# Output projection of a decoder layer in two halves of row tiles, all of w_o held, and the second norm taken up by row groups

## The chip, the cores and the metric

One Trainium2 chip, all 8 cores. Each core runs the same program on its own rows (1024 prompt rows and 128 sample rows, and 128 more prompt rows ahead of them for the window); no core waits for another. The metric is the device time of the slowest core in microseconds. Before: median 2091.23 us of 3 runs (2091.14 to 2091.29). Five engines work side by side: PE (TensorE, matrix products and transposes), DVE (VectorE), ACT (ScalarE), POOL (GpSimd) and SP (SyncE). In this kernel POOL and SP mostly issue DMAs.

## The reference

One decoder layer. What matters here is its second half:

```
z = rms_norm(x, g_mix) @ w_in             # also: short conv, windowed attention
merged = sigmoid(gate_c) * y_conv + sigmoid(gate_a) * y_attn
h  = x + merged @ w_o                     # output projection, 2048 x 2048
hn = rms_norm(h, g_ffn)                   # second norm
h  = h + (silu(hn @ w_gate) * (hn @ w_up)) @ w_down      # D_FF = 5632
y  = rms_norm(h, g_final)

def rms_norm(x, g):                       # over the 2048 of a row
    return x * rsqrt(mean(x * x) + 1e-6) * g
```

The matrix products take bf16 and sum in float32.

## The kernel before

A core has 1152 rows, nine row tiles of 128 (i = 0 to 8). A product is done in groups of 16 matmuls (K = 2048 in chunks of 128), each group filling one of the 8 PSUM banks; all of them go through the helper `group`, so their line is L480. Every engine runs its own instruction list in the written order, and semaphores tie the lists together (`wait_ge` ahead of an instruction, `then_inc` behind it).

The stages in order are: first norm; input projections with attention and conv; the merge (48 steps of four products, from about 510 to 884 us, DVE sums at L1246 to L1251 writing `mergedT`); the output projection; the second norm; then 11 blocks of gate and up (`gu`) and down (`dn`), PHASES giving their order (gu 0, gu 1, dn 0, gu 2, dn 1, ...); last the final norm.

Weights come through six slots of 1 MB, `wslots` (bf16, converted from float32 on the way), filled by POOL in the order of the table `loads`: load n goes to slot n % 6 and waits until the use of load n - 6 is over, which is what the table's semaphore and count say. The output projection needs eight such loads (column block nb = 0 to 3, two halves of K each).

The output projection is PE's loop over nb and, inside, over the nine row tiles: 36 groups, bank g % 8. DVE adds each to the residual in `h_acc` (L1260); the rows of x come into `h_acc` by nine SP loads (L358) issued when the last merge product is done, with g_ffn behind them on the same queue (L361).

The second norm starts when all 36 groups are added. For each row tile ACT squares and sums the 2048 columns (L970) and takes the root (L972), DVE takes the reciprocal (L1264) and scales the rows into `hn_b` (L1272), PE transposes them in 16 steps into two banks (L780), and ACT (L976) and DVE (L1277) copy one bank each to `hnT`. Two `hn_b` buffers and two pairs of banks let neighbouring tiles overlap. PE starts gu 0 only when all of `hnT` is there. `hnT` lies at the address of `mergedT`. In gu, for each of four column parts mi and three row groups (512, 512, 128 rows), PE does a gate group and an up group; ACT applies silu (L994), DVE multiplies (L1301).

Of the kernel before, what the change touches and what calls it, by code (L numbers as in the profile page):

```python
# [8 lines left out]
F32 = mybir.dt.float32  # L9
# [40 lines left out]
def build():  # L50
# [41 lines left out]
    with stack:  # L92
# [130 lines left out]
        loads += [(1, p_wo, (n // 2 + 1) * 9) for n in range(8)]  # L223
# [36 lines left out]
        m_sq, m_rs, m_xb, m_tp, m_ev0, m_ev1 = (sem("m_" + n) for n in ("sq", "rs", "xb", "tp", "ev0", "ev1"))  # L260
        a_gu, v_gu, v_dn = sem("a_gu"), sem("v_gu"), sem("v_dn")
# [5 lines left out]

        NT2 = 36 * (NJ - 2)
        bank_read = []
        for kind, j in PHASES[:-2]:  # L270
            for n in range(12 if kind == "gu" else 36):
                if kind == "gu":
                    bank_read += [(a_gu, 12 * j + n + 1), (v_gu, 12 * j + n + 1)]
                else:
                    bank_read.append((v_dn, 36 * j + n + 1))
        bank_read += [(v_dn, NT2 + n + 1) for n in range(36)]

# [28 lines left out]

        def v3(ap):
            return ap.rearrange("p (s t) -> p s t", t=8)

        gate_bank, down_bank, n = [], [], 0  # L310
        for kind, j in PHASES[:-1]:
            if kind == "gu":
                gate_bank += [(n + 2 * i) % 8 for i in range(12)]
                n += 24
            else:
                down_bank += [(n + i) % 8 for i in range(36)]
                n += 36
# [5 lines left out]
        def _(e):  # L323
# [56 lines left out]
        def _(e):  # L380
# [89 lines left out]
        def _(e):  # L470
# [300 lines left out]

            e.wait_ge(v_wo, 36)
            for i in range(9):
                e.wait_ge(m_xb, i + 1)
                if i >= 2:
                    e.wait_ge(m_ev0, i - 1)
                    e.wait_ge(m_ev1, i - 1)
                for c in range(KC):
                    o = bank16((i % 2) * 2 + c // 8)[:, (c % 8) * 128:(c % 8 + 1) * 128]
                    ins = e.transpose(out=o, in_=hn_b[i % 2][:, c * 128:(c + 1) * 128], identity=ident_b)  # L780
# [643 lines left out]
```

## Time and profile before

| | |
|---|---|
| median of 3 runs | 2091.23 us |
| the profiled execution, slowest core | 2089.55 us |
| span of its trace (core 2, first to last instruction) | 2088.0 us |
| spans of the 8 cores | 2077.4 to 2088.0 us |
| mean granted PE clock, by core | 0.982 to 0.985 |
| PE busy | 1947.5 us, 93% of the span |
| DVE, ACT, POOL busy | 734.1, 363.0, 175.9 us |

Unless a core is named, rows are those of core 2, the slowest. Times are us from the start of its span. "Idle before" stands in brackets behind an instruction, with what ended it. The granted clock is a share of 2.4 GHz: 1.00 is 2.4 GHz and 0.50 is 1.2 GHz. Busy PE time includes the fill of its pipeline, so that mean ns of one matmul is more than the step from one to the next.

### The profile page before, as it was taken

The page shows a single profiled execution, that of the slowest core. Times are in us where ns is not written, and L with a number is a line of the kernel's source. Part 1 is how long each engine was busy: PE and PEld are TensorE (multiplying, and loading weights), DVE is VectorE, ACT ScalarE, POOL GpSimd, SP SyncE. Part 2 cuts the span into 40 slices and gives each one's busy share as a digit, 9 for nine tenths or more (in the row PEclk, how much of TensorE's full clock was granted, in tenths as well). Part 3 has the DMA queues.
Part 4 walks back from the last instruction along what each step waited for, and adds up shares of the span by engine and source line. Part 5 has one row for each costly group of instructions (what it writes and reads, how often), then busy time and mean ns, then how long its engine had stood idle before and what let it go on. Part 6 is the DMA issues. An engine that isn't in the chain of part 4 may idle for free.

```text
span 2088.0 us, 31583 instructions; the slowest of 8 cores (2077.4 to 2088.0 us)
## 1 busy us (share of the span) xinstructions
PE 1947.5 (93%) x12520; PEld 1021.6 (49%) x12520; DVE 734.1 (35%) x1416; ACT 363.0 (17%) x815; POOL 175.9 (8%) x192
## 2 busy tenths in 40 slices
PE   2599996799999999989799999999999999999998
PEld 2465554455555555534445454545454454545453
DVE  3424565564122222211511415151432415052427
ACT  2315443342111111100411000000000000000023
POOL 3100022201000000100000000000010000000000
PEclk9999998899999999999799999999999999999999
DMA  9727243456366555496633736354563745354424
GB/s 215 135 37 125 37 51 44 49 65 77 51 74 74 61 61 61 65 264 80 76 48 56 101 51 81 51 81 47 75 79 52 92 59 83 41 82 51 71 61 162
DMA packets 210312, 163.20 MB, mean 78 GB/s; under 512 B 15540, under 2 KB 194422, under 8 KB 206264
## 3 DMA queue, kind: packets, MB, share of 16 engines
q0 software_dynamic: 200448, 123.74, 47.1%
q1 hardware_dynamic: 9720, 37.43, 5.6%
q8 instruction: 103, 1.69, 0.3%
q14 instruction: 41, 0.34, 0.1%
HBM read 274.79 MB, written 14.03 MB: 138 GB/s over the span
## 4 chain that ended last, share of the span: by engine, by line
PE 86%; DMA 5%; DVE 4%; issue 3%; ACT 2%; SPq 0%; POOL 0%; DVEq 0%; ACTq 0%; POOLq 0%
PE psum L480 76%; PE psum L567 7%; DMA arena<-w_o 2%; DMA arena<-ck 1%; DMA arena<-x_ext 1%; DVE arena L1055 1%; DVE arena L1272 1%; ACT arena L918 1%; DMA arena<-hsel 1%; ACT arena L911 1%; PE psum L640 1%; PE psum L513 1%; PE psum L651 1%; PE psum L623 0%; DVE arena L1187 0%
## 5 line engine op out<-in xcount | busy, mean ns | idle before, releaser
L480 PE MATMUL psum<-arena 128*128 128x512 bf16 (+3 forms) x9744 | 1611.8, 328 | 8.2 <-DMA arena<-w_o 5.8
L480 PEld LDWEIGHTS psum<-arena 128*128 128x128 bf16 x9744 | 825.5, 98 | 792.7 <-issue 18.0
L1301 DVE TENSOR_TENSOR arena<-arena,psum 128x512 bf16<-128x512 f32 x132 | 73.2, 554 | 612.4 <-PE psum L480 612.4
L1307 DVE TENSOR_TENSOR arena<-arena,psum 128x512 f32<-128x512 f32 x360 | 246.5, 687 | 75.0 <-PE psum L480 74.3
L567 PE MATMUL psum<-arena 128*128 128x512 bf16 x1024 | 240.1, 383 | 0.0
L994 ACT ACTIVATE arena<-psum 128x512 f32<-128x512 f32 x132 | 64.8, 491 | 896.1 <-PE psum L480 896.1
L567 PEld LDWEIGHTS psum<-arena 128*128 128x128 bf16 x1024 | 96.8, 99 | 99.9 <-issue 3.3
L1246 DVE TENSOR_TENSOR arena<-arena,psum 128x512 f32<-128x512 f32 (+1 forms) x48 | 26.6, 554 | 251.6 <-PE psum L480 251.6
L963 ACT ACTIVATE arena<-psum 128x512 f32<-128x512 f32 (+1 forms) x96 | 47.2, 491 | 322.0 <-PE psum L480 321.3
L389 POOL DMA_DIRECT2D arena<-w_g x22 | 25.2, 1147 | 690.6 <-PE psum L480 690.6
L389 POOL DMA_DIRECT2D arena<-w_in x38 | 39.5, 1046 | 493.6 <-PE psum L480 373.3
L911 ACT ACTIVATE arena<-arena 128x256 f32<-128x256 f32 x128 | 63.8, 499 | 81.7 <-DVE arena L1173 81.4
L513 PE MATMUL psum<-arena 128*128 128x128 bf16 x160 | 18.7, 310 | 62.9 <-DVE arena L1055 62.9
L1167 DVE TENSOR_TENSOR arena<-psum,arena 128x512 f32<-128x512 f32 x64 | 44.2, 690 | 92.7 <-PE psum L623 77.5
L1260 DVE TENSOR_TENSOR arena<-arena,psum 128x512 f32<-128x512 f32 x36 | 24.8, 688 | 108.5 <-PE psum L480 74.5
L513 PEld LDWEIGHTS psum<-arena 128*128 128x128 bf16 x160 | 16.3, 145 | 63.4 <-issue 63.4
L1173 DVE TENSOR_REDUCE arena<-arena 128x2 f32<-128x512 f32 x64 | 43.9, 685 | 2.1
L389 POOL DMA_DIRECT2D arena<-w_d x22 | 16.5, 749 | 311.2 <-PE psum L480 311.2
L1187 DVE TENSOR_SCALAR arena<-arena 128x255 bf16<-128x255 f32 x128 | 40.6, 361 | 0.2 <-DVE arena L1179 0.2
L1249 DVE TENSOR_TENSOR arena<-arena,psum 128x512 f32<-128x512 f32 (+1 forms) x48 | 26.6, 554 | 36.9 <-PE psum L480 36.9
L640 PE MATMUL psum<-arena 128*128 128x128 bf16 x256 | 24.7, 218 | 14.6 <-ACT arena L918 14.5
L970 ACT ACTIVATE arena<-arena 128x2048 bf16<-128x2048 f32 x9 | 17.1, 1902 | 108.1 <-DVE arena L1260 108.1
(133 smaller groups left out, 749.1 us busy)
## 6 DMA issues: line engine op xcount, KB each, us to landing
arena<-w_in POOLq DMA_DIRECT2D x22, 1024.0 KB, 20.2
arena<-w_g POOLq DMA_DIRECT2D x22, 1024.0 KB, 13.3
arena<-w_u POOLq DMA_DIRECT2D x22, 1024.0 KB, 17.7
arena<-w_d POOLq DMA_DIRECT2D x22, 1024.0 KB, 8.8
arena<-x_ext SPq DMA_DIRECT2D x19, 1024.0 KB, 10.5
arena<-w_in POOLq DMA_DIRECT2D x16, 768.0 KB, 12.0
arena<-w_o POOLq DMA_DIRECT2D x8, 1024.0 KB, 31.9
y<-arena SPq DMA_DIRECT2D x8, 1024.0 KB, 4.0
```

The lines of the kernel that those rows point to most:

```text
L389: e.dma_start(out=t[:, 0:nk * ncols].rearrange("p (k n) -> p k n", k=nk), in_=src[r0:r0 + nk * 128, c0:c0 + ncols].rearrange("(k p) n -> p ...
L480: ins = e.matmul(out, lhsT=l, rhs=r, start=(k == 0), stop=(k == last))
L513: ins = e.transpose(out=o, in_=xn_b[i % 2][:, c * 128:(c + 1) * 128], identity=ident_b)
L567: ins = e.matmul(out, lhsT=l, rhs=r, start=(k == 0), stop=(k == 15))
L640: ins = e.transpose(out=bank16(5)[:, c0:c0 + 128], in_=pbs[s % 2][:, u, kk * 128:(kk + 1) * 128], identity=ident_b)
L911: e.activation(out=sb, in_=sb, func=AF.Exp, bias=stat[:, st + u:st + u + 1], accum_out=stat[:, st + 2 + u:st + 3 + u]).then_inc(a_e, 1)
L963: e.activation(out=sg[(it % 2) * 2 + j][:, 0:n], in_=bank((it % 2) * 4 + j)[:, 0:n], func=AF.Sigmoid).then_inc(a_mg, 1)
L994: e.activation(out=sgl[it % NSG][:, 0:n], in_=bank(gate_bank[it])[:, 0:n], func=AF.Silu).then_inc(a_gu, 1)
L1167: e.tensor_tensor(out=sbs[s % 3], in0=bank(3 + s % 2), in1=bias_p[:, s // 8 * 2:s // 8 * 2 + 2, :].rearrange("p u k -> p (u k)"), op=ALU.a ...
L1173: e.tensor_reduce(out=stat[:, st:st + 2], in_=sbs[s % 3].rearrange("p (u k) -> p u k", u=2), axis=AX.X, op=ALU.max, negate=True).then_inc( ...
L1301: e.tensor_tensor(out=guT[j % 2][:, mi, r0:r0 + n], in0=sgl[it % NSG][:, 0:n], in1=bank(gate_bank[it] + 1)[:, 0:n], op=ALU.mult).then_inc( ...
L1307: e.tensor_tensor(out=hs, in0=hs, in1=bank(down_bank[g]), op=ALU.add).then_inc(v_dn, 1)
```

## The change

All of w_o is held at once. Six of its eight loads use the slots; two (loads 3 and 4, the second half of nb = 1 and the first of nb = 2) go to two buffers of their own, `wo_x`, and are issued first, after the merge stage's last loads. The 36 groups are done in the order WO_ORDER: all four column blocks of row tiles 0 to 4 (20 groups), then all four of tiles 5 to 8 (16 groups). The first groups wait only for the merge steps that wrote their rows.

Each column block of a row is squared and summed by itself as it is added (ACT), a short DVE sum joins the four, and root, reciprocal and scaling follow tile by tile. The transposes of tiles 0 to 4 stand on PE behind groups 23, 25, 27, 29 and 31, those of tile 5 behind group 35, and those of tiles 6, 7, 8 behind the first three gate and up pairs of gu 0. A turn takes two banks from the one sequence of banks that all groups use. gu 0 goes by row group first (four column parts of rows 0 to 511, then of 512 to 1023, then the last 128), so it waits for four row tiles, then eight, then nine. g_ffn is loaded between the fifth and sixth tile of x. The weight slots of gu 0 are given back at 20 and 24 products of gu 0 (before: 12 and 24).

```diff
-        hn_b = [at(KB(112) + i * 4096, [D], BF16) for i in range(2)]
-        hjunk = at(KB(120), [D], BF16)
-        guT = [at(KB(112) + i * 9216, [4, TR], BF16) for i in range(2)]
+        wo_x = [at(KB(128) + i * 8192, [4096], BF16) for i in range(2)]
+        hn_b = [at(KB(72), [D], BF16), at(KB(112), [D], BF16)]
+        hjunk = at(KB(116), [512], BF16)
+        hsum = at(KB(117), [9, 4], F32)
+        guT = [at(KB(121) - i * 9216, [4, TR], BF16) for i in range(2)]
-        loads += [(1, p_wo, (n // 2 + 1) * 9) for n in range(8)]
+        loads += [(1, p_wo, 20 + 4 * (nb + 1)) for nb in (0, 0, 1, 2, 3, 3)]
+        WO_SLOT = [W_O, W_O + 1, W_O + 2, None, None, W_O + 3, W_O + 4, W_O + 5]
...
-                loads += [(1, p_gu, (j * 2 + n // 2 + 1) * 12) for n in range(4)]
+                loads += [(1, p_gu, (20 if n < 2 else 24) if j == 0 else (j * 2 + n // 2 + 1) * 12) for n in range(4)]
...
+        WO_ORDER = [(i, nb) for nb in range(4) for i in range(5)] + [(i, nb) for nb in range(4) for i in range(5, 9)]
+        def turn_after(g):
+            return {23 + 2 * r: r for r in range(5)}.get(g, 5 if g == 35 else None)
+        def place(where, read, count):
+            where.append(len(bank_read) % 8)
+            bank_read.append((read, count))
+        def place_turn(r):
+            place(turn_bank, m_ev0, r + 1)
+            bank_read.append((m_ev1, r + 1))
+        for g in range(36):
+            place(wo_bank, v_wo, g + 1)
+            if turn_after(g) is not None:
+                place_turn(turn_after(g))
...
@@ -304,17 +335,12 @@
+        def gu_part(j, n):
+            return (n % 4, n // 4) if j == 0 else (n // 3, n % 3)
...
@@ -356,9 +382,11 @@
             e.wait_ge(p_mg, 16 * 3 * 4)
             for i in range(9):
                 e.dma_start(out=h_acc[:, i, :], in_=x_ext[128 + i * 128:128 + (i + 1) * 128, :]).then_inc(h_in[i], 16)
-            e.wait_ge(st_kvo, 16 * 34)
-            e.dma_start(out=g_bc, in_=bcast_rows(g_ffn, 128)).then_inc(c_g2, 16)
+                if i != 4:
+                    continue
+                e.wait_ge(st_kvo, 16 * 34)
+                e.dma_start(out=g_bc, in_=bcast_rows(g_ffn, 128)).then_inc(c_g2, 16)
...
@@ -453,9 +481,17 @@
-            for nb in range(4):
-                load(W_O + 2 * nb, w_o, 0, 8, nb * 512, 512)
-                load(W_O + 2 * nb + 1, w_o, 1024, 8, nb * 512, 512)
+            def wo_load(n):
+                if WO_SLOT[n] is not None:
+                    load(WO_SLOT[n], w_o, n % 2 * 1024, 8, n // 2 * 512, 512)
+                else:
+                    e.dma_start(out=wo_x[n - 3].rearrange("p (k n) -> p k n", k=8),
+                                in_=w_o[n % 2 * 1024:n % 2 * 1024 + 1024, n // 2 * 512:n // 2 * 512 + 512].rearrange("(k p) n -> p k n", p=128)).then_inc(ld_x[n - 3], 16)
+            e.wait_ge(st_cst, 32)
+            for n in (3, 4, 0, 1, 2, 5, 6, 7):
+                wo_load(n)
...
@@ -756,33 +792,6 @@
-            for nb in range(4):
-                wait_load(W_O + 2 * nb)
-                wait_load(W_O + 2 * nb + 1)
-                wt = [wk(W_O + 2 * nb + k // 8, 8)[:, k % 8, :] for k in range(KC)]
-                for i in range(9):
-                    g = nb * 9 + i
-                    if g == 0:
-                        e.wait_ge(v_mg, 3 * 48)
-                    if g >= 8:
-                        e.wait_ge(v_wo, g - 7)
-                    group(bank(g % 8), [(mergedT[:, k, i * 128:(i + 1) * 128], wt[k]) for k in range(KC)]).then_inc(p_wo, 1)
...
@@ -790,19 +799,57 @@
+                elif pos < 4:
+                    e.wait_ge(v_mg, 3 * 46 + 2)
+                else:
+                    e.wait_ge(v_mg, 3 * 48)
...
+            def turn_rows(r):
+                e.wait_ge(m_xb, r + 1)
+                for h in range(2):
+                    bk = next_bank().bitcast(BF16)
+                    for c in range(8):
+                        ins = e.transpose(out=bk[:, c * 128:(c + 1) * 128], in_=hn_b[r % 2][:, (8 * h + c) * 128:(8 * h + c + 1) * 128], identity=ident_b)
+                ins.then_inc(m_tp, 1)
...
+            for g, (i, nb) in enumerate(WO_ORDER):
+                if g < 20 and i == 0:
+                    for n in (2 * nb, 2 * nb + 1):
+                        if WO_SLOT[n] is None:
+                            e.wait_ge(ld_x[n - 3], 16)
+                        else:
+                            wait_load(WO_SLOT[n])
+                if g == 0 or g == 4:
...
+                group(next_bank(), [(mergedT[:, k, i * 128:(i + 1) * 128], wo(2 * nb + k // 8)[:, k % 8, :]) for k in range(KC)]).then_inc(p_wo, 1)
+                if turn_after(g) is not None:
+                    turn_rows(turn_after(g))
             def gate_up(j):
-                for mi in range(4):
+                for it in range(12):
+                    mi, gi = gu_part(j, it)
...
+                    if j == 0 and mi == 0:
+                        e.wait_ge(m_ev0, min(9, 4 * gi + 4))
+                        e.wait_ge(m_ev1, min(9, 4 * gi + 4))
...
+                    if j == 0 and it < 3:
+                        turn_rows(6 + it)
...
@@ -963,35 +1010,55 @@
+            def square2(g):
+                i, nb = WO_ORDER[g]
+                if g == 0:
+                    e.wait_ge(v_mg, 3 * 48)
+                else:
+                    e.wait_ge(m_sq, g)
+                e.wait_ge(v_wo, g + 1)
+                e.activation(out=hjunk, in_=h_acc[:, i, nb * 512:(nb + 1) * 512], func=AF.Square, accum_out=hsum[:, i, nb:nb + 1]).then_inc(m_sq, 1)
+            def root2(i):
+                e.wait_ge(m_sm, i + 1)
...
+            def gate(it):
...
+                    e.wait_ge(st_cst, 32)
+                    e.wait_ge(p_wo, 36)
...
+            for g in range(20):
+                square2(g)
+            for b in range(16):
+                if b % 2 == 0 and b < 10:
+                    root2(b // 2)
+                if b >= 14:
+                    root2(b - 9)
+                square2(20 + b)
+                if b % 2 == 1 and 3 <= b < 13:
+                    evict2((b - 3) // 2)
+            root2(7)
+            evict2(5)
+            root2(8)
...
+            for it in range(12 * NJ):
+                gate(it)
+                if it < 3:
+                    evict2(6 + it)
...
@@ -1251,21 +1318,23 @@
...
+            def residual(g):
+                i, nb = WO_ORDER[g]
...
+            def sum2(i):
+                e.wait_ge(m_sq, 16 + i if i < 5 else 28 + i)
+                e.tensor_reduce(out=stat[:, 16 + i:17 + i], in_=hsum[:, i, :], axis=AX.X, op=ALU.add).then_inc(m_sm, 1)
             def scale2(i):
...
+                e.wait_ge(m_rs, i + 1)
+                e.reciprocal(out=stat[:, 16 + i:17 + i], in_=stat[:, 16 + i:17 + i]).then_inc(v_mr, 1)
...
+            for g in range(20):
+                residual(g)
+            for b in range(16):
+                if b % 2 == 0 and b < 10:
+                    sum2(b // 2)
+                    scale2(b // 2)
+                if b >= 14:
+                    sum2(b - 9)
+                    scale2(b - 9)
+                residual(20 + b)
+                if b % 2 == 1 and 3 <= b < 13:
+                    evict2((b - 3) // 2)
+            sum2(7)
+            evict2(5)
+            sum2(8)
+            scale2(7)
...
+                    if j == 1 and n == 0:
+                        e.wait_ge(m_tp, 9)
...
+                    if j == 0 and n < 3:
+                        evict2(6 + n)
+                        if n == 0:
+                            scale2(8)
```

What stands on PE at the end of the output projection, before. Names in brackets are semaphores: `v_wo` counts residual adds, `m_xb` scaled row tiles, `m_ev0` and `m_ev1` the copies to `hnT` by ACT and DVE, `w_landed` weight slots.

```order
L480 MATMUL psum<-arena 128x512 [waits v_wo]
L480 MATMUL psum<-arena 128x512 x15
L780 MATMUL psum<-arena 128x128 [waits v_wo,m_xb]
L780 MATMUL psum<-arena 128x128 x15
L780 MATMUL psum<-arena 128x128 [waits m_xb]
L780 MATMUL psum<-arena 128x128 x15
L780 MATMUL psum<-arena 128x128 [waits m_xb,m_ev0,m_ev1]
L780 MATMUL psum<-arena 128x128 x15
```

And now on PE, from the second bank of the turn of tile 4 (after group 31) on, with groups 32 to 35 between it and the turn of tile 5:

```order
L814 MATMUL psum<-arena 128x128 [waits m_ev1]
L814 MATMUL psum<-arena 128x128 x7
L516 MATMUL psum<-arena 128x512 [waits v_wo]
L516 MATMUL psum<-arena 128x512 x15
L516 MATMUL psum<-arena 128x512 [waits v_wo]
L516 MATMUL psum<-arena 128x512 x15
L516 MATMUL psum<-arena 128x512 [waits m_ev0]
L516 MATMUL psum<-arena 128x512 x15
L516 MATMUL psum<-arena 128x512 [waits m_ev1]
L516 MATMUL psum<-arena 128x512 x15
L814 MATMUL psum<-arena 128x128 [waits m_xb,v_wo]
L814 MATMUL psum<-arena 128x128 x7
```

The transposes (L814) now stand among product groups (L516); the last two rows are the turn of tile 5, right behind the 36th group.

POOL's weight loads from the last of the merge stage on, before (`p_mg` counts merge products, `p_wo` groups of the output projection):

```order
L389 DMA arena<-w_in 128x16x256 [waits p_mg] x2
L454 DMA arena<-w_co 128x8x256 [waits p_mg]
L455 DMA arena<-w_ao 128x8x256
L389 DMA arena<-w_o 128x8x512 [waits p_mg] x6
L389 DMA arena<-w_o 128x8x512 [waits p_wo] x2
```

And now:

```order
L417 DMA arena<-w_in 128x16x256 [waits p_mg] x2
L482 DMA arena<-w_co 128x8x256 [waits p_mg]
L483 DMA arena<-w_ao 128x8x256
L488 DMA arena<-w_o 128x8x512 [waits st_cst]
L488 DMA arena<-w_o 128x8x512
L417 DMA arena<-w_o 128x8x512 [waits p_mg] x6
```

Two loads moved ahead of the six that wait for slots of the merge stage (`st_cst` is the store of the conv state), and none waits for the output projection any more.

## Rows read from the trace of the kernel before

**Rows 1.** the page: busy time of the engines, and the chain that ended last

```profile
PE 1947.5 (93%) x12520; PEld 1021.6 (49%) x12520; DVE 734.1 (35%) x1416; ACT 363.0 (17%) x815; POOL 175.9 (8%) x192
...
PE 86%; DMA 5%; DVE 4%; issue 3%; ACT 2%; SPq 0%; POOL 0%; DVEq 0%; ACTq 0%; POOLq 0%
```

**Rows 2.** the chain in order of time, 870 to 1120 us (start, us, what)

```profile
884.54 37.14 DMA arena<-w_o
...
921.93 95.30 PE psum L480 x432
...
1048.12 72.04 PE psum L480 x419
```

**Rows 3.** timeline of PE, 870 to 1060 us (start, us, engine, line, operation; idle before it)

```profile
884.93 31.24 PE L480 MATMUL psum<-arena 128*128 128x512 bf16 x144 [0.94 <-DVE arena L1251]
921.93 95.28 PE L480 MATMUL psum<-arena 128*128 128x512 bf16 x432 [5.75 <-DMA arena<-w_o]
1020.94 1.53 PE L780 MATMUL psum<-arena 128*128 128x128 bf16 x16 [3.73 <-DVE arena L1272]
1023.47 1.87 PE L780 MATMUL psum<-arena 128*128 128x128 bf16 x16 [0.99 <-DVE arena L1272]
...
1048.12 12.23 PE L480 MATMUL psum<-arena 128*128 128x512 bf16 x47 [1.48 <-ACT arena L976]
```

**Rows 4.** windows from 1048 us: busy us of each engine, granted clock, DMA share

```profile
1048.00:1052.00 4.00, 3.88 (x10) 1.40 (x11) 0.00 (x0) 0.00 (x0) 0.00 (x0) 0.50 0.03 8
1052.00:1054.00 2.00, 2.00 (x11) 0.91 (x10) 0.00 (x0) 0.26 (x1) 0.00 (x0) 0.99 0.00 0
```

**Rows 5.** timeline of POOL, 780 to 900 us: when the weight loads are issued

```profile
790.96 2.29 POOL L389 DMA_DIRECT2D arena<-w_in  x2 [42.76 <-PE psum L480]
...
837.75 2.63 POOL L389 DMA_DIRECT2D arena<-w_o  x3 [42.76 <-PE psum L480]
884.54 2.63 POOL L389 DMA_DIRECT2D arena<-w_o  x3 [44.16 <-PE psum L480]
```

**Rows 6.** DMA issue at 884.5 us: size of each, us to landing

```profile
arena<-w_o POOLq DMA_DIRECT2D x1, 1024.0 KB, 37.1
```

**Rows 7.** the w_o loads, smallest, median, largest us to landing

```profile
DMA to landing us min/median/max: 10.7/31.9/52.7
```

**Rows 8.** timeline of DVE and SP, 880 to 935 us: residual adds and x_ext loads

```profile
884.08 6.04 SPq L358 DMA_DIRECT2D arena<-x_ext  x9
...
924.25 0.69 DVE L1260 TENSOR_TENSOR arena<-arena,psum 128x512 f32<-128x512 f32 x1 [3.31 <-DMA arena<-x_ext]
```

**Rows 9.** timeline of PE on core 3, 905 to 940 us

```profile
916.62 23.64 PE L480 MATMUL psum<-arena 128*128 128x512 bf16 x101 [3.29 <-DMA arena<-w_o]
```

**Rows 10.** windows of core 3 from 918 us, columns as rows 4

```profile
918.00:922.00 4.00, 4.00 (x15) 1.56 (x14) 0.63 (x1) 0.00 (x0) 0.00 (x0) 0.70 1.00 252
922.00:926.00 4.00, 4.00 (x20) 1.83 (x19) 1.21 (x2) 0.00 (x0) 0.00 (x0) 1.00 1.13 160
```

**Rows 11.** groups by form, 520 to 884 us (merge stage)

```profile
L480 PE MATMUL psum<-arena 128*128 128x512 bf16 x1488 | 323.8, 379 | 0.0
...
L480 PE MATMUL psum<-arena 128*128 128x128 bf16 x768 | 45.5, 219 | 0.0
```

**Rows 12.** timeline of the attention stage, 296 to 304 us

```profile
296.60 0.39 PE L640 MATMUL psum<-arena 128*128 128x128 bf16 x4
...
296.82 3.62 PE L567 MATMUL psum<-arena 128*128 128x512 bf16 x16
```

**Rows 13.** windows in the attention stage

```profile
400.00:500.00 100.00, 91.24 (x777) 52.21 (x778) 60.18 (x168) 39.27 (x104) 10.81 (x13) 0.97 0.57 66
```

**Rows 14.** instructions of L780: shortest, median, longest ns

```profile
L780 PE MATMUL psum<-arena x144: 217/314/314, 1020.9 to 1046.3; 128*128 128x128 bf16 x144
```

**Rows 15.** instructions of L1272, as rows 14

```profile
L1272 DVE SCALAR_TENSOR_TENSOR arena<-arena x9: 2340/2343/2351, 1018.4 to 1042.1; 128x2048 bf16<-128x2048 f32 x9
```

**Rows 16.** timeline of POOL, 1079 to 1116 us

```profile
1113.15 1.50 POOL L389 DMA_DIRECT2D arena<-w_d  x2 [28.74 <-PE psum L480]
```

More of the change, by code:

```diff
@@ L272, in build @@
                 if kind == "gu":
-                    bank_read += [(a_gu, 12 * j + n + 1), (v_gu, 12 * j + n + 1)]
-                else:
-                    bank_read.append((v_dn, 36 * j + n + 1))
-        bank_read += [(v_dn, NT2 + n + 1) for n in range(36)]
+                    place(gate_bank, a_gu, 12 * j + n + 1)
+                    bank_read.append((v_gu, 12 * j + n + 1))
+                    if j == 0 and n < 3:
+                        place_turn(6 + n)
+                else:
+                    place(down_bank, v_dn, 36 * j + n + 1)
+        for n in range(36):
+            place(down_bank, v_dn, NT2 + n + 1)
         G3 = [(0, 512), (512, 512), (1024, 128)]
@@ L756, in _ @@
                         it += 1
-            for nb in range(4):
-                wait_load(W_O + 2 * nb)
-                wait_load(W_O + 2 * nb + 1)
-                wt = [wk(W_O + 2 * nb + k // 8, 8)[:, k % 8, :] for k in range(KC)]
-                for i in range(9):
-                    g = nb * 9 + i
-                    if g == 0:
-                        e.wait_ge(v_mg, 3 * 48)
-                    if g >= 8:
-                        e.wait_ge(v_wo, g - 7)
-                    group(bank(g % 8), [(mergedT[:, k, i * 128:(i + 1) * 128], wt[k]) for k in range(KC)]).then_inc(p_wo, 1)
[L772 to L780, printed above, removed]
-                ins.then_inc(m_tp, 1)
-            e.wait_ge(m_ev0, 9)
-            e.wait_ge(m_ev1, 9)
             pos = 0
@@ L796, in gate_up @@
             def gate_up(j):
-                for mi in range(4):
+                for it in range(12):
+                    mi, gi = gu_part(j, it)
+                    r0, w = G3[gi]
                     n = W_GU[j] + 2 * (mi // 2)
                     ms = slice(mi % 2 * 128, (mi % 2 + 1) * 128)
-                    for gi, (r0, w) in enumerate(G3):
-                        for u in range(2):
-                            if mi % 2 == 0 and gi == 0:
-                                wait_load(n + u)
-                            bk = next_bank()
-                            group(bk[:, 0:w], [(wk(n + u, KC)[:, k, ms], hnT[:, k, r0:r0 + w]) for k in range(KC)]).then_inc(p_gu, 1)
+                    if j == 0 and mi == 0:
+                        e.wait_ge(m_ev0, min(9, 4 * gi + 4))
+                        e.wait_ge(m_ev1, min(9, 4 * gi + 4))
+                    for u in range(2):
+                        if mi % 2 == 0 and gi == 0:
+                            wait_load(n + u)
+                        group(next_bank()[:, 0:w], [(wk(n + u, KC)[:, k, ms], hnT[:, k, r0:r0 + w]) for k in range(KC)]).then_inc(p_gu, 1)
+                    if j == 0 and it < 3:
+                        turn_rows(6 + it)
@@ L1251, in _ @@
                 e.tensor_tensor(out=mergedT[:, it // 3, r0:r0 + n], in0=m0[:, 0:n], in1=m1[:, 0:n], op=ALU.add).then_inc(v_mg, 1)
-            for g in range(36):
-                i, nb = g % 9, g // 9
+            def residual(g):
+                i, nb = WO_ORDER[g]
                 if nb == 0:
@@ new lines, in products @@
+            def products(j):
+                for n in range(12):
+                    mi, gi = gu_part(j, n)
+                    r0, w = G3[gi]
+                    it = 12 * j + n
+                    e.wait_ge(a_gu, it + 1)
+                    e.wait_ge(p_gu, 2 * it + 2)
+                    if j == 1 and n == 0:
+                        e.wait_ge(m_tp, 9)
+                    if j >= 2 and n == 0:
+                        e.wait_ge(p_dn, 36 * (j - 1))
+                    e.tensor_tensor(out=guT[j % 2][:, mi, r0:r0 + w], in0=sgl[it % NSG][:, 0:w], in1=bank((gate_bank[it] + 1) % 8)[:, 0:w],
+                                    op=ALU.mult).then_inc(v_gu, 1)
+                    if j == 0 and n < 3:
+                        evict2(6 + n)
+                        if n == 0:
+                            scale2(8)
```

66 lines of the change are left out of this document (16 added, 50 removed).

## The prediction

> **What bounds the kernel now.** I read the page first: PE is busy for 93% of the span and holds 86% of the chain that ended last [rows 1]. So a change pays only where PE stands still or runs at the lower clock, and what it adds to PE's own list costs its full length. Next the chain in order of time around the change: it leaves PE twice, for a w_o transfer that ends just before 921.93 and for the norm between the last w_o group and 1048.12 [rows 2]. The PE timeline gives the sizes. PE idles 0.94 us ahead of the first w_o group and 5.75 us, ended by the w_o transfer, ahead of the tenth (144 matmuls are nine groups of 16). The last group ends at 921.93 + 95.28 = 1017.21, and the first gate group starts at 1048.12: a gap of 30.91 us that holds only the nine turns of 16 transposes, each 1.5 to 1.9 us, with waits between [rows 3]. Last the granted clock: 0.50 from 1048 to 1052 us and 0.99 after it, so the first gate groups still pay for the gap [rows 4].
>
> **The steady prices.** 27 groups take 95.28 us [rows 3]. About 1.9 us of it is a spell at half clock behind the wait, so one group is (95.28 - 1.9)/27 = 3.46 us. A matmul with 128 columns, which a transpose is too, takes 45.5/768 = 0.059 us in a full stream at full clock [rows 11]; a turn of 16 is then 0.95 us, nine are 8.5 us.
>
> **Part 1, the norm's gap.** After the change PE goes from group 35 to a turn to gu 0 without a written wait for the whole norm. Removed: 30.91 us. Also gone is the half clock behind it: 3.88 us of work at 0.50 [rows 4], half of it lost, 1.9 us. Added: nine turns inside the stream. Bounds for these: 8.5 us at full clock, 9 x 1.87 = 16.8 us at the pace seen at half clock [rows 3]. In the attention stage four transposes between wide matmuls occupy 0.39 us [rows 12]; with 0.22 us for one alone (the shortest) [rows 14] this leaves 3 steps of 0.057 us. That is the case nearest to the new one, so I take 8.5 us. Net: 30.91 + 1.9 - 8.5 = 24.3 us.
>
> Here a rule speaks against the change. The shortest and median transposes in the gap last 0.217 and 0.314 us [rows 14], but 16 of them end in 1.87 us, so they overlap [rows 3]. The Trainium skill (TensorEngine Tiling (Array Packing), Part 4: PE-mode transpose) gives about 275 ns for one 128x128 bf16 transpose in a kernel and says that transposes don't engage the full clock as matmuls do. By that figure taken as a step, the 144 would add an estimated 39.6 us and the change would lose about 3 us; the trace does not agree, at 1.87/16 = 0.117 us a step even at half clock.
>
> **Is the norm really covered?** The tightest place is the turn of tile 5, behind group 35. Its scaling may start when group 33 is added. A whole norm step, scaling, transposes, copies and waits, comes every 30.91/9 = 3.43 us before, with 2.34 us of it the scaling [rows 3, 15]. With the add of 0.69 us [rows 8] the scaled tile is there at most 4.1 us after group 33 ends, and PE comes to it 2 x 3.46 = 6.9 us after: 2.8 us to spare. Tile 6 follows one such step and an add later, 8.2 us, and PE wants it at 6.9 + 0.95 + 6.9 = 14.8 us. Tiles 0 to 4 are complete before group 20 and have a step for every two groups (6.9 us). ACT and DVE have the time: before, DVE works 0.69 us in each 3.46. Cover gone would cost about 3.4 us for each late step. gu 0 waits for its first four tiles, ready long before. The slots of its first weight pair come free later (at 20 products, not 12), near 1081 us; they take the second pair of gu 1, wanted some 35 us on; the down weights are asked for when gu 0 ends, as before. I cost both at nothing: before, the chain stays on PE for 72 us from 1048.12 on, through the same blocks [rows 2], and 35 us is near the median of the w_o loads, 31.9 us [rows 7], which had x_ext beside them; these have nothing beside them but two loads of down weights.
>
> **Part 2, the wait for w_o.** Of eight loads the two new ones are issued behind those of 791 us, 90 us ahead of use. Three go at 837.8 as before, three at 884.5 as before [rows 5]. Column block 2 wants the first of these three after ten groups instead of nine, since blocks 0 and 1 are now complete with five tiles each. PE starts 0.94 us earlier (it waits for merge steps long done), at 883.99, and gets there at 883.99 + 34.6 = 918.6. The load issued at 884.5 took 37.1 us [rows 6]; it shared the DMA engines with nine x_ext loads and g_ffn, issued at 884.08, whose last x tile arrives just before 924.25 [rows 8]. All of that is issued at the same moment in the same amount; g_ffn only changes places with four x tiles. So it lands at 921.7 again, PE waits 3.3 us, not 5.75 + 0.94 with one group less behind it. The gain is exactly one group: 3.46 us. The next two loads land by 886.3 + 52.7 = 939.0 [rows 5, 7]; block 3 wants them at 921.9 + 17.3 + 1.9 = 941.1. This is close, and a late one shows as a second wait.
>
> Does the shorter wait still cost the clock? On core 3 PE waited only 3.29 us at this place [rows 9] and still had 0.70 in the next 4 us, then 1.00 [rows 10]. So I keep the loss of 1.9 us, and nothing is won there.
>
> **Sum.** 24.3 + 3.5 = 27.8 us. As a check by absolute times: 921.93 + 26 x 3.46 + 1.9 + nine turns 8.5 + gu 0. gu 0 lasted 1113.15 - 1048.12 = 65.0 us with 1.9 us of half clock [rows 3, 16], so 63.1: it ends at 1085.4, 27.7 us before 1113.15. What follows is the same work with the same loads. The profiled execution ran 2089.55 us with a span of 2088.0: it becomes 2061.8, span 2060.2. The median of the runs is 1.7 us over that execution, so for the median I say **2091.23 - 27.8 = 2063.4 us**. The other slow cores (1, 4, 6) have the same structure.
>
> **Rivals.**
> A. The clock does not fall, or the transfer is there in time, since PE waits less. For it: the wait nearly halves. Against: core 3. Time 2063.4 - 1.9 = 2061.5, and down to 2058.2 if the 3.3 us of waiting go too.
> B. The second half of the w_o loads decides more than before. If the first of the three comes as late as the mean of this one and the last, (921.7 + 939.0)/2 = 930.3, PE loses 8.6 us more: 2072. For it: with x tiles and g_ffn DMA is the busiest here, and both queues take turns. Against: same issues at the same moment.
> C. The norm isn't fully hidden: scaling, root and turn follow each other with semaphores, and ACT loads a function table somewhere. One or two late steps cost 3.4 to 6.9 us: 2067 to 2070. Half-clock turns throughout (16.8 instead of 8.5 us) give 2071.7.
> D. On the other side: the turns break the stream so that PE is granted half its clock from the first turn (behind group 23) to the third pair of gu 0. That stretch is 12 groups, 6 gate and up groups and the turns, 18 x 3.46 + 8.5 = 70.8 us at full clock; at half clock it takes as much again, and the time is 2063.4 + 70.8 = 2134. It makes the change slower than before once 27.8 us of work run at half clock. For it: the turns in the gap did run at half clock. Against: PE idled nearly half of that gap (nine turns of at most 1.87 us in 30.91), while from 400 to 500 us, with transposes strewn among products, the clock was 0.97 [rows 13].
> E. The transposes stand in the stream one by one, without overlap: 144 x 0.314 = 45.2 us [rows 14] instead of 8.5, so 2063.4 + 36.7 = 2100, slower too; the rule on transposes quoted above points this way. Against: 16 of them in 1.87 us, and 4 in 0.39 [rows 3, 12].
> That the change doesn't do what it says is excluded by the order on PE: the turns do stand among the products.
>
> **How the numbers follow.** Forecast 0.70, A 0.09, B 0.08, C 0.11, D 0.01, E 0.01. The range goes from A's lower part to between C and B, 2058 to 2070. Within 0.2% (4.2 us, about what a measurement tells from no change) lies only a mixture of B and C with more of each: 0.01. Faster 0.96, slower 0.03, which is D, E and something I don't see.
>
> **What would show it.** Right: PE from the last w_o group to the first gate group without a gap, one turn of about 0.95 us between; granted clock 1.00 there; one PE wait of 3 to 3.5 us ended by w_o after ten groups, followed by some 4 us of half clock; no wait at block 3; gu 0 ending near 1085 us; the rest of the trace shifted by 27 to 28 us. Wrong: a turn's transposes waiting for L1341 (the new line of the scaling), a group waiting for L1346 or L1029 (the copies), a turn lasting over 1.5 us, a second w_o wait, or any new wait for weights in gu 1.

## The result, and the profile after

The changed kernel takes 2061.14 us (median of 4 runs), the kernel before beside it 2091.26 us: 30.1 us less. The ratio of the two is 0.9851, with a 95% interval of 0.9832 to 0.987. Executions in which the cores of one die ran at a lower clock occur with either kernel and are left out of this ratio and of every time below; one of the four behind 2061.14 is such a run, and the middle of the other three is 2060.89 us. The forecast was 2063.4 us, range 2058 to 2070.

The profiled execution took 2061.39 us, its slowest core (4) 2059.9 us. This is the page of the changed kernel: busy time, chain, and the group of the product matmuls with the idle time ahead of it.

```profile
PE 1936.6 (94%) x12520; PEld 1014.9 (49%) x12520; DVE 734.9 (36%) x1425; ACT 370.7 (18%) x869; POOL 175.7 (9%) x192
...
PE 88%; DMA 4%; DVE 3%; issue 3%; ACT 2%; SPq 0%; POOL 0%; DVEq 0%; ACTq 0%; POOLq 0%
...
L516 PE MATMUL psum<-arena 128*128 128x512 bf16 (+3 forms) x9744 | 1610.8, 328 | 3.9 <-DMA arena<-w_o 3.9
```

PE is busy 11 us less than before [rows 1], although its work is the same: less of it is done at half clock. The turns alone account for some 7 us of this, since a turn was busy for 1.87 us in the gap [rows 3] and is busy for 1.06 us now (below). The chain has more of PE, 88%.

The timeline of PE on core 4, across the whole stretch that was changed (start, us, instruction, idle before in brackets):

```profile
922.42 50.18 PE L516 MATMUL psum<-arena 128*128 128x512 bf16 x224 [3.95 <-DMA arena<-w_o]
972.43 1.06 PE L814 MATMUL psum<-arena 128*128 128x128 bf16 x16
973.33 7.07 PE L516 MATMUL psum<-arena 128*128 128x512 bf16 x32
...
1003.63 1.06 PE L814 MATMUL psum<-arena 128*128 128x128 bf16 x16
1004.52 13.98 PE L516 MATMUL psum<-arena 128*128 128x512 bf16 x64
1018.34 1.06 PE L814 MATMUL psum<-arena 128*128 128x128 bf16 x16
1019.23 7.07 PE L516 MATMUL psum<-arena 128*128 128x512 bf16 x32
...
1041.74 1.06 PE L814 MATMUL psum<-arena 128*128 128x128 bf16 x16
1042.63 87.58 PE L516 MATMUL psum<-arena 128*128 128x512 bf16 x557
```

This is the row to read first. There is no bracket anywhere behind the first line: from 922.42 on PE never idles in this stretch. The step from a turn to the product behind it is 973.33 - 972.43 = 0.90 us, and every other is 0.89 or 0.90 us. Before, 30.91 us lay between the last w_o group and the first gate group [rows 3]; now a turn of 0.89 us lies there. The one bracket, 3.95 us ended by w_o, is what is left of the 5.75 us [rows 3].

Windows of core 4: busy us and count of PE, PEld, DVE, ACT, POOL, granted clock, DMA share, GB/s.

```profile
918.00:922.00 4.00, 0.47 (x3) 0.00 (x0) 0.69 (x1) 0.72 (x2) 0.00 (x0) 1.00 1.02 304
922.00:926.00 4.00, 3.58 (x9) 1.32 (x10) 0.00 (x0) 0.00 (x0) 0.00 (x0) 0.57 1.05 316
1008.00:1044.00 36.00, 36.00 (x216) 18.29 (x215) 17.57 (x23) 10.31 (x20) 2.28 (x2) 1.00 0.70 111
```

Behind the wait the clock is lower (0.57; before, core 2 had 0.53 in its first 4 us behind the wait); from 1008 to 1044 us, with four turns among the products, it is 1.00. Before, gu 0 began at 0.50 [rows 4].

Where gu 0 ends shows in POOL's list, where the down weights are asked for:

```profile
1081.44 1.14 POOL L417 DMA_DIRECT2D arena<-w_g  x1 [59.83 <-PE psum L516]
...
1085.03 1.50 POOL L417 DMA_DIRECT2D arena<-w_d  x2 [1.31 <-PE psum L516]
```

It ends at 1085.0 us, against 1113.15 [rows 16]. The forecast was 1085.4.

### The profile page after: what moved, and what is told of

Read it like the earlier page. It is cut to its first block, busy times and chain, and to the rows that moved or that the text cites. A ratio compares the mean times of both kernels' runs of the same rounds, so it can differ in the third digit from the quotient of the medians.

```text
span 2059.9 us, 31741 instructions; the slowest of 8 cores (2045.8 to 2059.9 us)
## 1 busy us (share of the span) xinstructions
PE 1936.6 (94%) x12520; PEld 1014.9 (49%) x12520; DVE 734.9 (36%) x1425; ACT 370.7 (18%) x869; POOL 175.7 (9%) x192
## 4 chain that ended last, share of the span: by engine, by line
PE 88%; DMA 4%; DVE 3%; issue 3%; ACT 2%; SPq 0%; POOL 0%; DVEq 0%; ACTq 0%; POOLq 0%
PE psum L516 76%; PE psum L603 7%; DMA arena<-w_o 2%; DMA arena<-ck 1%; DVE arena L1122 1%; PE psum L549 1%; PE psum L527 1%; ACT arena L965 1%; DMA arena<-hsel 1%; ACT arena L958 1%; PE psum L676 1%; PE psum L687 1%; PE psum L659 0%; DVE arena L1254 0%; PE psum L814 0%
## 5 line engine op out<-in xcount | busy, mean ns | idle before, releaser
L516 PE MATMUL psum<-arena 128*128 128x512 bf16 (+3 forms) x9744 | 1610.8, 328 | 3.9 <-DMA arena<-w_o 3.9
L516 PEld LDWEIGHTS psum<-arena 128*128 128x128 bf16 x9744 | 824.7, 98 | 784.4 <-issue 10.5
L1379 DVE TENSOR_TENSOR arena<-arena,psum 128x512 bf16<-128x512 f32 (+1 forms) x132 | 73.1, 554 | 602.2 <-PE psum L516 602.2
L1042 ACT ACTIVATE arena<-psum 128x512 f32<-128x512 f32 (+1 forms) x132 | 64.7, 490 | 885.8 <-PE psum L516 885.7
L1010 ACT ACTIVATE arena<-psum 128x512 f32<-128x512 f32 (+1 forms) x96 | 47.1, 490 | 322.0 <-PE psum L516 321.4
L1327 DVE TENSOR_TENSOR arena<-arena,psum 128x512 f32<-128x512 f32 x36 | 24.5, 686 | 80.6 <-PE psum L516 63.3
L549 PEld LDWEIGHTS psum<-arena 128*128 128x128 bf16 x160 | 16.3, 144 | 63.4 <-issue 63.4
L1021 ACT ACTIVATE arena<-arena 128x512 bf16<-128x512 f32 x36 | 22.7, 629 | 105.7 <-DVE arena L1327 105.4
```

The source lines that it names most:

```text
L516: ins = e.matmul(out, lhsT=l, rhs=r, start=(k == 0), stop=(k == last))
L549: ins = e.transpose(out=o, in_=xn_b[i % 2][:, c * 128:(c + 1) * 128], identity=ident_b)
L1010: e.activation(out=sg[(it % 2) * 2 + j][:, 0:n], in_=bank((it % 2) * 4 + j)[:, 0:n], func=AF.Sigmoid).then_inc(a_mg, 1)
L1042: e.activation(out=sgl[it % NSG][:, 0:w], in_=bank(gate_bank[it])[:, 0:w], func=AF.Silu).then_inc(a_gu, 1)
L1379: e.tensor_tensor(out=guT[j % 2][:, mi, r0:r0 + w], in0=sgl[it % NSG][:, 0:w], in1=bank((gate_bank[it] + 1) % 8)[:, 0:w], op=ALU.mult).the ...
```

## The same stretch on every core

No core waits for another, so a trace holds eight measurements. They differ mostly by what came before this stretch: over all the kernels here PE waited between 16.3 and 24.3 us for cache keys in the attention stage, depending on core and execution. To take this out I read from each core's trace when its first x tile is issued, which is when the merge's last product is done (SP's row, as in [rows 8]), and subtract it from the core's span. For core 2 before this is 2088.0 - 884.1 = 1203.9 us. The range over the eight cores of each profiled execution, their median, and the waits for w_o:

| kernel | rest of the span, us | median | PE waits for w_o, us |
|---|---|---|---|
| before | 1201.1 to 1204.6 | 1203.3 | 2.9 to 6.1 |
| after | 1171.9 to 1175.9, and 1171.5 to 1177.7 in a second execution | 1173.1 and 1174.1 | 1.1 to 4.6 |
| all of w_o held, nothing else | 1196.0 to 1197.8 | 1197.2 | none |
| norm by tiles, nothing else | 1177.1 to 1180.2 | 1179.2 | 4.6 to 7.7 |
| both, in column order | 1170.2 to 1171.1 | 1170.4 | none |
| after, with x tiles held back | 1169.9 to 1170.8 | 1170.2 | none |
| after, transposes twice | 1180.0 to 1184.7 | 1182.2 | 1.9 to 4.1 |
| after, tile 5 turned early | 1178.2 to 1183.5 | 1179.9 | 0 to 3.5 |
| after, gu 0 in the old order | 1175.0 to 1179.7 | 1177.1 | 1.4 to 4.1 |

The core that is slowest before has 1203.9, the one after 1175.9: 28.0 us, where the sum said 27.8. Between the medians of the cores it is 29 to 30.

## Experiments

### One half of the change: all of w_o held

```diff
-        loads += [(1, p_wo, (n // 2 + 1) * 9) for n in range(8)]
+        loads += [(1, p_wo, 9 * (nb + 1)) for nb in (0, 0, 1, 2, 3, 3)]
...
+            for n in (3, 4, 0, 1, 2, 5, 6, 7):
+                wo_load(n)
...
```

The kernel before, with the two extra buffers and the load order of the change.

> The kernel before with all of w_o held (two more buffers, loads 3 and 4 issued ahead), and nothing else changed. My theory: only the wait of 5.75 us ahead of the tenth group and the half clock behind it (1.9 us) go, 7.6 us, so 2083.6 us; the gap of the norm stays at 30.9 us. Rival (holding w_o is what the change lives on): a gain well over 10 us. Rival (the wait only moves, to column block 2 or 3): 2091.

Measured: 2083.5 us (middle of five runs), ratio 0.9963 (0.9949 to 0.9977), 7.7 us less than before by the ratio. PE on its slowest core:

```profile
886.40 124.27 PE L491 MATMUL psum<-arena 128*128 128x512 bf16 x564 [1.15 <-DVE arena L1268]
1014.40 1.86 PE L797 MATMUL psum<-arena 128*128 128x128 bf16 x16 [3.73 <-DVE arena L1289]
...
1042.29 17.68 PE L491 MATMUL psum<-arena 128*128 128x512 bf16 x98 [1.86 <-ACT arena L993]
```

All 36 groups are one piece of 124.27 us; the wait is gone. The norm's gap stays, 1042.29 - (886.40 + 124.27) = 31.6 us, and so does the idle ahead of the first group, 1.15 us. On the rest of the span the gain is 6.1 us between the medians, since the median core before waited 4.5 us, not 5.75. So holding w_o by itself is worth the wait and the half clock behind it and no more, as expected.

### The other half: the norm by tiles

```diff
-        WO_ORDER = [(i, nb) for nb in range(4) for i in range(5)] + [(i, nb) for nb in range(4) for i in range(5, 9)]
+        WO_ORDER = [(i, nb) for nb in range(4) for i in range(9)]
...
-            return {23 + 2 * r: r for r in range(5)}.get(g, 5 if g == 35 else None)
+            return g - 30 if g >= 30 else None
...
-        loads += [(1, p_wo, 20 + 4 * (nb + 1)) for nb in (0, 0, 1, 2, 3, 3)]
+        loads += [(1, p_wo, (n // 2 + 1) * 9) for n in range(8)]
...
+            sum2(0)
+            for k in range(7):
+                residual(29 + k)
+                scale2(k)
+                sum2(k + 1)
+                if k >= 1:
+                    evict2(k - 1)
...
```

The cut shows the changed kernel against this one. The halves are given up here: tile 0 is complete with group 27 in column order too, and one tile more with each group. `hnT` of a tile may be written then, since its part of `mergedT` is used up.

> The norm taken up tile by tile, with the eight loads of w_o through the six slots and the column-block order of the kernel before: turns of tiles 0 to 5 behind groups 30 to 35, of 6 to 8 behind the first three pairs of gate and up. My theory: the gap of 30.9 us and the half clock behind it go, nine turns at 0.89 us come in: 30.9 + 1.9 - 8.0 = 24.8 us, so 2066.4 us, with the w_o wait of 5 to 6 us still there. Rival (the two halves are needed to cover the norm, since DVE needs 4.05 us a tile against 4.35 us of PE): turns wait for scaled tiles, 5 to 15 us less gained, 2072 to 2081.

Measured: 2065 and 2069 us in its two runs, ratio 0.9883 (0.9862 to 0.9905), which is 24.5 us less. PE on core 2:

```profile
925.46 78.49 PE L513 MATMUL psum<-arena 128*128 128x512 bf16 x352 [7.10 <-DMA arena<-w_o]
1004.08 1.05 PE L811 MATMUL psum<-arena 128*128 128x128 bf16 x16
1004.97 3.62 PE L513 MATMUL psum<-arena 128*128 128x512 bf16 x16
1008.42 1.06 PE L811 MATMUL psum<-arena 128*128 128x128 bf16 x16
```

The turns follow each other every 4.34 us (1008.42 - 1004.08), a group and a turn, with no wait: DVE keeps up with a tile in every group. (On three other cores one turn has 0.16 us ahead of it, put down to issue.) The w_o wait is there, 7.10 us: the 0.94 us of the earlier start only made it longer. The rival that the halves are needed to cover the norm is out.

### Both, in column order

The same, with the loads of the change (all of w_o held). The cut is against the kernel of the experiment before this one.

```diff
-        loads += [(1, p_wo, (n // 2 + 1) * 9) for n in range(8)]
+        loads += [(1, p_wo, 9 * (nb + 1)) for nb in (0, 0, 1, 2, 3, 3)]
+        WO_SLOT = [W_O, W_O + 1, W_O + 2, None, None, W_O + 3, W_O + 4, W_O + 5]
...
```

> As the norm alone, and all of w_o held: column-block order over all nine tiles, so that block 2 is wanted only after 18 groups, near 946 us, when its load (landing near 922) is long there. My theory: the gains of the two runs above add, 24.8 + 7.6 + 0.9 (the earlier start, no longer eaten by a wait) = 33.3 us against the kernel before, 2058, or 5.8 us (wait 3.9, half clock 1.9) below the changed kernel, 2055.3. Rival (the halves are what makes the norm fit): not faster than the changed kernel, 2061 or more.

Measured: 2056.6 us in the middle of four runs, ratio 0.9833 (0.9815 to 0.985), 34.9 us less than before. One window over the whole stretch on core 0, columns as above:

```profile
886.00:1048.00 162.00, 160.98 (x859) 78.34 (x874) 56.02 (x80) 41.61 (x98) 9.50 (x9) 1.00 0.72 130
```

Clock 1.00 throughout (on this core a few matmul records are missing, hence 160.98 busy us). The two parts of the change and the earlier start (0.9 us) add up to within 2 us: on the rest of the span the kernel before is shortened by 6.1 us by holding, by 24.1 us by the norm, and by 32.9 us by both. The time, 2056.6 us, lies between the two sums of the expectation. The changed kernel sits 2.7 to 3.7 us above this one on that measure. Its order wants the third column block after ten groups, not after eighteen, and that it is the wait which makes the difference shows in the next experiment, where the changed order without the wait is as fast as this one. The two halves of row tiles are thus not what gains here; they cost the wait.

### The wait that is left

```diff
+                e.wait_ge(p_wo, 12)
                 e.wait_ge(st_kvo, 16 * 34)
                 e.dma_start(out=g_bc, in_=bcast_rows(g_ffn, 128)).then_inc(c_g2, 16)
```

The changed kernel, where SP holds g_ffn and, behind it, x tiles 5 to 8 until 12 groups are done.

> The changed kernel, with g_ffn and the x tiles 5 to 8 issued only when 12 groups of the output projection are done. My theory: the w_o load that PE waits for is slow (37.5 us) because nine x tiles and g_ffn share the DMA engines with it; with five x tiles beside it it lands before 918 us, the wait of 3.9 us and the half clock go, 2055.3 us. Rival (the load is slow in itself, or waits for something else): lands after 37 us again, 2061. Rival (the held loads now come in the way of column block 3): a new wait at about 937 us of 2 to 5 us, 2058 to 2061.

Measured: 2056.9 us, ratio 0.9834 (0.9819 to 0.985), 34.6 us less than before. The w_o load that PE waited for, in the changed kernel and then in this one (engine, size, us to landing), and a window of this one:

```profile
arena<-w_o POOLq DMA_DIRECT2D x1, 1024.0 KB, 37.5
```

```profile
arena<-w_o POOLq DMA_DIRECT2D x1, 1024.0 KB, 25.4
```

```profile
886.00:941.00 55.00, 55.00 (x257) 24.91 (x256) 10.52 (x17) 10.84 (x30) 2.62 (x3) 1.00 0.88 227
```

It lands after 25.4 us instead of 37.5, PE has 55.00 busy us of 55 and clock 1.00. And this is how the two queues shared the 16 DMA engines between 890 and 910 us in the changed kernel (packets, MB, share):

```profile
q1 hardware_dynamic: 678, 5.01, 74.4%
q0 software_dynamic: 646, 0.66, 27.5%
```

The x tiles' queue moved 5.01 MB and the w_o queue 0.66 MB in the same 20 us, in nearly equal numbers of packets (678 and 646): x packets are about 7.4 KB, those of w_o 1 KB. The Trainium skill (DMA: Bandwidth & Descriptors, Queues, rings and completion order) says that each DMA engine takes turns between the queues a packet at a time; the counts agree. So the w_o loads get 33 GB/s as long as x is on its way. The mechanism is as expected. The gain over the changed kernel is about 4 us between the times and 2.9 to 3.9 us on the rest of the span, not 5.8 us: the sum took both terms from the slowest core, while the middle one of the eight had waited 2.2 us, not 3.95, and most of them had no half clock to win back, as is shown below.

### The changed kernel again

> The changed kernel itself, timed again beside the kernel before. The first comparison gave 30.1 us between the medians, the two profiled executions 28.2 us, my sum 27.8 us. If my sum holds, the surplus is scatter between executions (which core is slowest, and how long it waited for cache keys in the attention stage): 2063 us, 28 us below before. If a term was too small, the 30 us come again: 2061.

The same file on another chip than the four experiments above, no edit. Measured: 2063.4 us in the middle of four runs, ratio 0.9857 (0.9837 to 0.9876); the kernel before took 2093.0 us beside it: again 30 us. So the surplus of two microseconds over the sum is not one odd execution. Part of it has a source: the sum let every core lose the clock behind the wait, while five of eight kept it in the first execution (below) and four of eight in this one.

### Twice the transposes

```diff
-                    for c in range(8):
+                    for c in list(range(8)) * 2:
```

> The changed kernel with each of the 144 transposes done twice. My theory: 16 transposes in the stream cost 0.89 us, so nine more turns cost 8.0 us: 2069 us, with the clock at 1.00. Rival (transposes cost the clock): more than 12 us, and windows below 1.00 between 970 and 1045 us. Rival (they do not overlap, 0.2 to 0.3 us each): 29 to 45 us more.

Measured: 2070 and 2072 us, ratio 0.9892 (0.9868 to 0.9916), about 7.3 us over the changed kernel of the same chip, and 8.1 us on the rest of the span. PE on core 4, a double turn and the products behind it, and a window:

```profile
1025.15 1.95 PE L814 MATMUL psum<-arena 128*128 128x128 bf16 x32
1026.94 7.07 PE L516 MATMUL psum<-arena 128*128 128x512 bf16 x31
```

```profile
970.00:1060.00 90.00, 89.47 (x622) 49.62 (x631) 37.63 (x49) 23.52 (x49) 6.85 (x6) 1.00 0.57 83
```

A double turn takes 1026.94 - 1025.15 = 1.79 us, twice 0.89, and the clock stays at 1.00 with 288 transposes in the stretch. Both rivals on the slow side, that transposes don't overlap or that they take the clock away, are out.

### The cover taken away

```diff
-            return {23 + 2 * r: r for r in range(5)}.get(g, 5 if g == 35 else None)
+            return {23 + 2 * r: r for r in range(5)}.get(g, 5 if g == 33 else None)
```

> The changed kernel with the turn of tile 5 behind group 33 in place of group 35, so that its cover of two groups is gone. In the changed kernel the scaled tile came 4.4 us after the end of group 33. My theory: PE waits 4.4 us there, the cover was real and its loss costs what the chain of add, square, root, reciprocal and scaling lasts; 2065.5 us, or up to 2067.4 if the clock falls. Rival (PE was not held by this chain at all, semaphores let it run on): 2061.

Measured: 2069.5 us, ratio 0.989 (0.9871 to 0.9909), 6 us over the changed kernel. On core 1, which kept its clock behind the w_o wait, PE and the clock around the turn of tile 5:

```profile
1010.12 1.86 PE L814 MATMUL psum<-arena 128*128 128x128 bf16 x16 [4.75 <-DVE arena L1341]
1011.78 14.47 PE L516 MATMUL psum<-arena 128*128 128x512 bf16 x64
```

```profile
1006.00:1012.00 6.00, 1.88 (x17) 1.84 (x18) 2.75 (x4) 0.81 (x3) 0.00 (x0) 0.78 0.04 5
1012.00:1016.00 4.00, 4.00 (x18) 1.70 (x17) 0.00 (x0) 0.00 (x0) 0.00 (x0) 0.90 0.00 0
```

PE stands 4.75 us for the scaling (L1341), and the wait takes the clock with it: 0.78 in the window that holds the wait and the turn, 0.90 in the next. All eight cores wait these 4.75 us and lose clock behind them. The wait was expected at 4.4 us. The expectation was written for a changed kernel at 2061 us, as 4.4 to 6.4 us more; on this chip that one takes 2063.4 us, and the 6.1 us more lie within it, at the end where the clock falls. The four cores that waited least for w_o (up to 1.93 us) have a rest of 1178.2 to 1178.8 us, against 1171.5 to 1173.4 for the four of the changed kernel on this chip that kept their clock; the medians differ by 5.8 us.

### gu 0 in the old order

```diff
-            return (n % 4, n // 4) if j == 0 else (n // 3, n % 3)
+            return (n // 3, n % 3)
...
-                    if j == 0 and it < 3:
-                        turn_rows(6 + it)
+                    if j == 0:
+                        for r in {0: (6, 7), 1: (8,)}.get(it, ()):
+                            turn_rows(r)
...
```

The slots of its first weight pair are given back at 12 products again.

> The changed kernel with gu 0 in the old order (rows 0 to 511, 512 to 1023, the last 128, for each column part in turn), so that tiles 6 and 7 are turned behind the first pair and tile 8 behind the second. My theory: PE waits for the copies of tile 7 (about 1.4 us) and of tile 8 (about 1.1 us): 2 to 3 us slower than the changed kernel, 2063 to 2064. Rival (the row-group order is what hides the last tiles' norm, 3.4 us each): 7 to 10 us slower, 2068 to 2071. Rival (it costs nothing): 2061.

Measured: 2067.5 us, ratio 0.9877 (0.9857 to 0.9896), 4.1 us over the changed kernel. PE on core 3: the turns of tiles 6 and 7 in one, and the two waits.

```profile
1028.68 1.95 PE L815 MATMUL psum<-arena 128*128 128x128 bf16 x32
1032.22 7.07 PE L517 MATMUL psum<-arena 128*128 128x512 bf16 x32 [1.59 <-ACT arena L1031]
...
1041.66 20.57 PE L517 MATMUL psum<-arena 128*128 128x128 bf16 x142 [1.48 <-ACT arena L1031]
```

Two waits of 1.59 and 1.48 us for ACT's copies (L1031), 3.07 us together where 2.5 were expected; on the other seven cores they are 1.50 and 1.48 us, and the clock stays at 1.00 behind them on all eight. The medians of the rest of the span differ by 3.0 us (1177.1 against 1174.1), which is these two waits. The times differ by 4.1 us, more than the 2 to 3 us that were expected; no trace here shows the remaining microsecond. So the row-group order of gu 0 is worth 3 to 4 us, not the norm of three tiles.

## Why the prediction held, point by point

- **The norm's gap**, 30.91 us: gone in full. In its place stands one turn of 0.89 us, and nothing waits for scaling or copies.
- **The turns**: put at 0.95 us each, measured 0.89 us (a step of 0.056 us per transpose); nine are 8.0 instead of 8.5 us. The row it came from [rows 11] counts busy time and so probably holds the fill of the pipeline now and then. The rule weighed against it, about 275 ns a transpose and no full clock, stands in the Trainium skill in TensorE: Matmul & The Clock Gate, Part 4: PE-mode transpose; the prediction names another page for it. The traces do not agree with it as the price of a stream among products: doubling the transposes added 7 to 8 us, not the 39.6 us that the prediction estimated, and the granted clock stayed at 1.00.
- **The cover**: put at 2.8 us to spare for tile 5. DVE on core 4:

```profile
1011.70 0.69 DVE L1327 TENSOR_TENSOR arena<-arena,psum 128x512 f32<-128x512 f32 x1 [2.76 <-PE psum L516]
...
1013.40 0.16 DVE L1337 RECIPROCAL arena<-arena 128x1 f32<-128x1 f32 x1 [0.94 <-ACT arena L1025]
1013.74 2.35 DVE L1341 SCALAR_TENSOR_TENSOR arena<-arena 128x2048 bf16<-128x2048 f32 x1 [0.17 <-DVE arena L1337]
...
1018.03 2.35 DVE L1341 SCALAR_TENSOR_TENSOR arena<-arena 128x2048 bf16<-128x2048 f32 x1 [0.17 <-DVE arena L1337]
...
1028.23 2.35 DVE L1341 SCALAR_TENSOR_TENSOR arena<-arena 128x2048 bf16<-128x2048 f32 x1 [0.17 <-DVE arena L1337]
```

Its scaling starts at 1013.74 and ends 2.35 us later at 1016.09, PE wants it at 1018.34 (timeline above): 2.25 us to spare. From one scaling to the next, with one add between, it is 4.29 us (1018.03 - 1013.74), not 4.1: for tiles 5 and 6 DVE sits 0.94 us behind ACT's square and root. From the end of group 33, two groups ahead of 1018.34 and so near 1011.4, the scaled tile took 4.7 us, not at most 4.1. Taking two groups of cover (6.9 us) away cost a wait of 4.75 us, so the margin was real and about 2.2 us.
- **The w_o wait**: the load was to land at 921.7 and PE to wait 3.3 us. It landed at 884.68 + 37.5 = 922.2 and PE waited 3.95 us, over the 3 to 3.5 us named as a sign; on the eight cores it waited 1.1 to 3.95. Counted from the first x tile, the first group behind the wait starts at 922.42 - 884.01 = 38.41 us, against 921.93 - 884.08 = 37.85 before, with one group less left to do. So the change gains 3.46 - 0.56 = 2.9 us here on the slowest cores, not a whole group. The next two loads were in time, and no second wait appeared.
- **The clock behind the wait**: this is the step that missed by most. I took core 3 before, which waited 3.29 us and fell to 0.70 [rows 9, 10], and let every core lose 1.9 us. Before, behind waits of 2.9 to 6.1 us, each of the eight cores had a window of 2 us at 0.50 to 0.55. In the changed kernel core 3 waited 3.04 us and lost nothing:

```profile
919.90 10.30 PE L516 MATMUL psum<-arena 128*128 128x512 bf16 x47 [3.04 <-DMA arena<-w_o]
```

```profile
918.00:922.00 4.00, 2.10 (x10) 1.00 (x11) 0.00 (x0) 0.47 (x2) 0.00 (x0) 1.00 1.03 290
922.00:926.00 4.00, 4.00 (x20) 1.83 (x19) 0.69 (x1) 0.72 (x2) 0.00 (x0) 1.00 1.11 258
```

while core 0 waited only 2.00 us and fell to 0.85 and 0.80:

```profile
916.03 14.15 PE L516 MATMUL psum<-arena 128*128 128x512 bf16 x56 [2.00 <-DMA arena<-w_o]
```

```profile
912.00:918.00 6.00, 4.00 (x15) 1.47 (x15) 0.69 (x1) 0.91 (x4) 0.00 (x0) 0.85 1.05 297
918.00:922.00 4.00, 4.00 (x16) 1.66 (x15) 0.57 (x1) 0.00 (x0) 0.00 (x0) 0.80 1.11 201
```

In the experiment with gu 0 in the old order core 6 waited 4.06 us and kept 1.00:

```profile
925.22 5.12 PE L517 MATMUL psum<-arena 128*128 128x512 bf16 x23 [4.06 <-DMA arena<-w_o]
```

```profile
926.00:930.00 4.00, 4.00 (x21) 1.79 (x19) 0.69 (x1) 0.28 (x1) 0.00 (x0) 1.00 1.02 280
```

Five of the eight cores kept their clock in the changed kernel, against none before. In its second execution four kept it, one of them behind 2.96 us, while another lost it behind 2.60 us. What in these waits decides was not settled; their length alone does not. On the slowest core, which fell to 0.57, the assumption came true. For the median over cores the whole sum was 1.4 to 2.4 us too cautious, and the clock half of rival A of the prediction was part of what happened.
- **The weights of gu 1 and down**: all idle time of PE ahead of product matmuls, 3.9 us in the whole span, is the w_o wait (the page, L516), so no later load was late.
- **Sum**: 27.8 us forecast, 28.0 us on the rest of the span of the slowest cores, 28.2 us between the two profiled executions (2089.55 and 2061.39), 30.1 us between the medians. That the sum meets the slowest cores to 0.2 us is in part luck: the turns cost 0.5 us less than forecast and the w_o wait gave 0.6 us less, and these two cancel. The two microseconds between the last two are covered only in part by the clock; which core is slowest in an unprofiled run, and with what wait for cache keys, the runs don't show, and that rest stays open.

## What to carry to other kernels

When a serial stage stands between two products, look when each of its inputs is complete, tile by tile: here the last column block of the output projection (groups 27 to 35) and the first pairs of gate and up are enough to cover the whole norm, and no reordering of the products was needed for it. A reordering that wants its weights earlier should be checked against the transfer that ends last; delaying what isn't needed yet (four of the nine x tiles and g_ffn) removed the wait that holding all of w_o had left, and gave, like the plain column order, a kernel 3 to 4 us faster than the changed one. Two queues with packets of 7.4 KB and 1 KB did not share the bandwidth evenly: 5.01 and 0.66 MB in 20 us.

## What the hardware showed that I had not expected

- A wait of PE of 2.00 us cost clock on one core and waits of 3.04 and 4.06 us cost none on others, with product matmuls on either side. Two waits of about 1.5 us each, between turns and products of gu 0, cost none on any of eight cores; one of 4.75 us for the scaling cost clock on all eight.
- Transposes in a stream of products run at 0.056 us a step and leave the granted clock at 1.00, even 288 of them in 90 us, though 16 at a time between waits had a granted clock of 0.50 (before, core 2, 1024 to 1048 us).
- Cores that run the same program differ by 14 us in one execution (2045.8 to 2059.9 us), most of it from before this stretch: the rest of the span differs by 4.0 us, and by 0.9 us in the two kernels where PE waits there neither for a transfer nor for the norm.
